# A two-block decoder kernel with its filling products of the zero tile taken out

### Which function is being tuned?

```python
def layer_norm(x, g, b):                       # first block, 4 times
    mu = jnp.mean(xf, axis=-1, keepdims=True)
    xc = xf - mu
    var = jnp.mean(xc * xc, axis=-1, keepdims=True)
    y = xc * lax.rsqrt(var + LN_EPS) * g + b

def rmsnorm(x, g):                             # second block
    y = xf * lax.rsqrt(jnp.mean(xf * xf, axis=-1, keepdims=True) + RMS_EPS)

def hier_moe(h, ...):                          # second block, once per layer
    g_idx = jnp.argmax(h @ grp_w + grp_b)      # 4 groups of 8 experts
    top_v, top_i = lax.top_k(e_logit of that group, 2)
    ... (silu(xblk @ w_gate[e]) * (xblk @ w_up[e])) @ w_down[e]   # summed by routing weight
```

### What does the change do?

`keep_busy` and all its calls are taken out. That is 5 + 4 products in each of `layer_norm` 0, 1 and 2 and 6 more in number 1 (33), 6 + 6 in each of the norms 2, 3, 4 and 5 (48), 8 in each of the two routings (16) and 10 in each of the two expert stages (20): 117 matmuls. The zero products that open an accumulation (in `layer_norm` 0 and 2, and in `combine`) stay. Nothing else is moved.

```diff
-            def keep_busy(n, bank_=5):
-
-                for _ in range(n):
-                    pe.matmul(T[:, bank_, :], zb[:, 0:P], zb[:, :], start=True, stop=True)
-
...
             def layer_norm(i):
                 ln_means(i)
-                keep_busy(5)
                 ln_vars(i)
                 if i % 2 == 0:
...
-                else:
-                    keep_busy(6)
                 ln_spread(i)
-                keep_busy(4, 1)
...
             def norm(r, k_tiles=KT, n=N2, sq=S1, off=0):
                 norm_sums(r, k_tiles, n, sq, off)
-                keep_busy(6)
                 norm_spread(r, n)
-                keep_busy(6)
...
                         ins.then_inc(full[u % 4], 1)
-                keep_busy(8)
                 pe.wait_ge(r["m_ready"], l + 1)
...
                 turn_hidden(tl, 0)
-                keep_busy(10, 3)
                 up(tl, 1, 3, second, tl + 1)
```

### What does the profiler show before the change?

One profiled execution on the slowest core, in us unless ns is written; L12 is line 12 of the kernel. 1 busy time (PEld: TensorE's weight loads), 2 busy tenths in 40 slices (PEclk: granted clock), 3 DMA queues, 4 the chain that ended last, 5 costly groups with the idle time before them and its releaser, 6 DMA issues. The chain is left out here.

```text
span 2243.5 us, 27812 instructions
## 1 busy us (share of the span) xinstructions
PE 2127.5 (95%) x10827; PEld 1369.3 (61%) x10827; DVE 867.3 (39%) x1880; ACT 361.2 (16%) x693; POOL 80.2 (4%) x84
## 2 busy tenths in 40 slices
PE   8999999999999999999999999999999898998896
PEld 7888887868888888555554444446647433333333
DVE  3376766234766669542111111123553311111112
ACT  2321112331111130220000000012122000000001
POOL 0000000000000010000000000010000000000000
PEclk9999999999999999999999999999999999999999
DMA  8656667332667675337999999995232699999995
GB/s 289 225 177 241 219 229 291 117 113 81 219 227 259 217 247 191 140 115 314 426 425 426 427 426 427 384 413 208 75 150 111 268 410 426 425 426 425 426 381 207
DMA packets 135462, 628.50 MB, mean 280 GB/s; under 512 B 8391, under 2 KB 14567, under 8 KB 101601
## 3 DMA queue, kind: packets, MB, share of 16 engines
q1 hardware_dynamic: 123024, 595.90, 66.9%
q0 software_dynamic: 10224, 27.19, 3.5%
q10 hardware_dynamic: 2144, 4.46, 0.5%
HBM read 606.41 MB, written 30.41 MB: 284 GB/s over the span
## 5 line engine op out<-in xcount | busy, mean ns | idle before, releaser
L782 PE MATMUL T<-ring,S 128*64 128x512 f32 x2112 | 484.8, 613 | 55.1 <-DMA ring<-in_exp_w_up 53.3
L782 PEld LDWEIGHTS T<-ring,S 128*64 128x64 f32 x2112 | 152.0, 141 | 341.5 <-issue 327.5
L664 PE MATMUL T<-X,ring 128*128 128x256 f32 x1536 | 337.6, 379 | 0.7 <-ACT X L1242 0.7
L664 PEld LDWEIGHTS T<-X,ring 128*128 128x128 f32 x1536 | 291.1, 190 | 40.5 <-issue 1.6
L1604 DVE SCALAR_TENSOR_TENSOR S<-ring,cs,S 128x512 f32<-128x512 f32 x336 | 229.4, 744 | 0.0
L813 PE MATMUL T<-ring,S 128*64 128x512 f32 x976 | 219.9, 592 | 0.0
L1845 DVE TENSOR_TENSOR S<-S,T 128x256 f32<-128x256 f32 x66 | 27.8, 421 | 446.9 <-ACT S L1327 446.9
L769 PE MATMUL T<-S 128*128 128x128 f32 x1600 | 187.5, 278 | 1.2 <-DVE S L1764 1.2
L769 PEld LDWEIGHTS T<-S 128*128 128x128 f32 x1600 | 184.5, 195 | 1.4 <-DVE S L1764 1.0
L672 PE MATMUL T<-S,ring 128*128 128x256 f32 x768 | 176.1, 382 | 9.6 <-DVE S L1632 9.6
L672 PEld LDWEIGHTS T<-S,ring 128*128 128x128 f32 x768 | 144.0, 190 | 43.0 <-DVE S L1632 24.5
(11 more groups left out here) (326 smaller groups left out, 1723.6 us busy)
## 6 DMA issues: line engine op xcount, KB each, us to landing
ring<-in_exp_w_gate SPq DMA_DIRECT2D x66, 2048.0 KB, 15.9
ring<-in_exp_w_up SPq DMA_DIRECT2D x66, 2048.0 KB, 23.7
ring<-in_exp_w_down SPq DMA_DIRECT2D x65, 2048.0 KB, 21.8
ring<-in_ffn_w_up SPq DMA_DIRECT2D x24, 2048.0 KB, 12.7
ring<-in_mod_w SPq DMA_DIRECT2D x24, 2048.0 KB, 8.0
ring<-in_ffn_w_down SPq DMA_DIRECT2D x12, 2048.0 KB, 7.9
y_rows<-zb POOLq DMA_DIRECT2D x4, 3072.0 KB, 26.1
ring<-in_kv_w SPq DMA_DIRECT2D x4, 2048.0 KB, 15.1
```

The costliest lines, as they stand in the source:

```text
L664: ins = pe.matmul(T[:, m % 2, h * S:(h + 1) * S], w[:, k, m * P:(m + 1) * P], x1[:, k, :], start=(k == 0), stop=(k == KT - 1))
L782: ins = pe.matmul(T[c * B:(c + 1) * B, s, :].rearrange("p (g n) -> p g n", g=2), xgT[:, k, s * B:(s + 1) * B], w[:, :, k * CH + c * 256:k ...
```

### How fast was the old version?

| | |
|---|---|
| median of 3 runs | 2241.81 us (2240.65 to 2242.3) |
| profiled execution | 2245.27 us, span 2243.5 us |
| TensorE busy (PE) | 2127.5 us, 95% |
| VectorE, ScalarE busy | 867.3 us (39%), 361.2 us (16%) |
| mean granted TensorE clock | 0.987 of full speed |
| DMA | 628.50 MB, mean 280 GB/s |
| filling products (L614) | 117, the first at 106.4, the last at 2229.6 us |

### What happened to the run time?

The kernel needs nearly the same time, 0.46% more.

| | before | after |
|---|---|---|
| median of 6 runs each | 2242.06 us (2239.92 to 2245.25) | 2251.4 us (2249.68 to 2256.72) |
| ratio, 95% interval | | 1.0046 [1.0036, 1.0057] |
| profiled execution, its span | 2245.27, 2243.5 us | 2254.46, 2252.7 us |
| mean granted TensorE clock | 0.987 | 0.976 |

What follows compares the result with a forecast made beforehand. It took TensorE as busiest but mostly waiting where the change acts, on VectorE, ScalarE and weights. A 6.4 us clock loss less a 1.5 us gain, about 5 us net, gave 2246.7 us, range 2240 to 2254.

Steps and rivals of the forecast that it cites:

- the direction: Whole kernel: slower without the fillers, chance 0.52; within 0.2% 0.42, faster 0.06.
- the size: Ten emptied stretches: 10 x 0.5 x 1.7 x 0.75 = 6.4 us lost, net of the gain about 5 us.
- the fillers lie in waits, not on the path: First layer norm wait grows from 0.36 to 1.44 us, last up's from 1.17 to 3.3 us; the first ends unchanged.
- little comes back where fillers outlasted VectorE: Final norm, the one before, second layer norm, head of first routing: about 0.36 us each, 1.5 us to gain.
- the clock is the price: Behind ten emptied waits of 1.4 to 3.3 us, TensorE's clock falls in about half, losing 1.7 us of work each.
- The strongest objection: Emptied waits: 1.4 us of waiting does not lower the clock at all; only 1.5 us come back, 2240.3 us.
- the work lost: Behind the emptied waits: ten places, half with a clock fall, 1.0 + 0.68 = 1.7 us of work each.
- The share that became time: Of the work lost at the low clock, part hides behind waits; factor 0.75.

### Why the direction was right and the size half of what came

**Main cause.** With the filling products gone TensorE idles 0.9 to 4.5 us at a time in the layer norms, norms, routings and in front of the last up products, its granted clock then falls from 1.00 (2.4 GHz) to 0.50 (1.2 GHz), and the real products behind those waits run at half speed for a while: the first 64 of the second feed-forward took 17.10 instead of 14.05 us, 16 router products 9.99 instead of 7.06 us. That made the kernel about 10 us slower (ratio 1.0046, 1.0036 to 1.0057). In the profile of the changed kernel the clock fell at all ten places that lost their fillers (three layer norms, three norms with products behind them, two routings, two last ups), in the profile before at none of them. With the layer norms' fillers alone put back the kernel took 1.0022 times the time before, with those of the norms and routings alone 1.0023, with those of the last up products alone 1.0052: the layer norms hold about half, the norms and routings about the other half, the last up products nothing that could be measured. With all 117 products in place but an eighth as wide it was still 1.0033 times (1.0020 to 1.0046), with the clock down at seven of the ten places, so having an instruction in the wait is not what the fillers gave.

**Right: the fillers lie in waits, not on the path.** The prediction added a filler's 0.216 us to the wait beside it and held that the wait would end at the same moment. So it came: 0.36 us became 1.44 us in the first layer norm, 1.17 us became 3.31 us in front of the first last up, and the next work began when ScalarE or the weights were ready.

**Right: little comes back where fillers outlasted VectorE.** It expected 0.36 us at each of four places, 1.5 us in all. In the final norm the spread now starts 0.06 us behind the reciprocal instead of 0.36 us. In the second layer norm the spread starts 1.36 us after the start of the last group of sums (388.40 - 387.04) instead of 1.67 us (387.58 - 385.91), and in the norm ahead of the second routing likewise 1.36 us (1738.69 - 1737.33) instead of 1.67 us (1730.42 - 1728.75), again 0.3 us each; in the second layer norm the gain was lost at once, since the spread itself ran at the lower clock and took 1.62 us for 1.00. At the head of the first routing it is under 0.1 us: the products that follow the fillers' place start 3.88 us after the last group ahead of it (1007.28 - 1003.40) instead of 3.96 us (996.02 - 992.06). That makes 1.0 us, not 1.5.

**Right: the clock is the price.** It read this from one wait of 1.97 us in the profile before, behind which 1.7 us of work were lost, and applied it to waits of 1.4 us. The strongest objection, that such waits leave the clock alone, would have given 2240.3 us and did not hold: in the first layer norm the stretch from 110 to 112 us had 0.50. That the one wait it read was followed by a fall at all was partly luck. That wait is untouched by the change and stands in all six traces (before, after, the four kernels with fillers put back) with 1.97 or 1.98 us, and the clock falls behind it in two of them, the kernel before and the one with the last ups' fillers put back.

The Trainium skill, on its page "TensorE: Matmul & The Clock Gate", section "Part 1: The HAM clock gate", says that the low level is the default and activity releases it. The traces agree in the level (0.50 and 1.00 in the rows) and in the direction: behind the ten filled waits 1.00 before the change, behind the same waits, empty, 0.50 after it.

**Half right: the size.** The sum was ten places x a half x 1.7 us x 0.75 = 6.4 us, less 1.5 us of gains, about 5 us. The term that was mis-sized is the work lost, 10 x 0.5 x 1.7 = 8.5 us. The profile after lost 27.3 us at these places: ten low stretches where five were expected, and 2.7 us in each and not 1.7, because the clock stayed down longer, up to 5.1 us of lost work in the third layer norm. Part of that is this one execution, which took 2254.46 us beside a median of 2251.4: in the three kernels with only some fillers put back the clock fell at 15 of the 20 places left empty. That is still more than the half that the prediction took. The share that became time was overstated in turn: about 10 of 27.3 us, 0.4 and not 0.75. The two errors partly cancelled, and to that extent the nearness of the forecast is luck. Two examples of what hid: the last up products of the first expert stage became 1.7 us longer, and the products behind the next step still began 18.24 us after their start, against 18.50 us with their fillers put back; and at the norm behind the first expert stage 3.4 us of work were lost while the shift between the traces stayed the same (+8.5 us ahead of it, +8.6 us behind), since the products there follow ScalarE's tiles as they come: behind the first product they waited 3.4 us for tiles in the trace before and 0.4 us in the one after.

**A reading of mine that fell.** Laid side by side, the two traces seemed to put nearly all of the loss into the layer norms, and that of the routings seemed to be given back in the expert stages. Putting back the fillers of norms and routings alone nevertheless returned half. One profile each way was not enough. The profile after happened to lose 10.2 us of work at the three layer norms; in the two kernels with other fillers put back, whose layer norms are just as empty, it was 5.1 us each, nothing at the first. And the profile before had a low clock at 1016 and at 1410 us where the one after had none, 1.7 us of work each time, which looked like time given back.

**Open.** How much one given wait costs differs between executions, and what decides it no run here shows. Behind the third layer norm, equally empty, 64 products took 17.10 us in the kernel without any fillers and 14.05 us in the ones with the fillers of norms and routings, or of the last ups, put back. The six runs of the changed kernel spread over 7.0 us (2249.68 to 2256.72), those of the kernel before over 5.3 us. Whether the narrow products gave a little back is open, since the intervals overlap. Norms and routings were not put back one by one, and which of the fillers within one layer norm would be enough was not tried.

### What carries over to other kernels?

Matmuls that compute nothing can pay where TensorE waits 1 to 3 us in a relay with other engines and dense products follow: price them by the granted clock behind the wait, not by their own time, and fill the wait with wide products, since the same number of narrow ones gave little or nothing back. They gave nothing in front of the last up products here, where the next step can wait for a transfer of its own; look for the wait that would swallow the loss before adding them. A loss of this kind varies from run to run, so several runs decide, and a shift table from one pair of traces can place it wrongly.

### What did the runs show of the hardware?

A wait shorter than the 1.97 us that the profile before showed can go ahead of a fall to 0.50: in the first layer norm of the changed kernel 1.44 us of waiting, then four groups of sums of 0.43 us with 0.17 us between them, and from 108 to 110 us the clock was already 0.73 on average. The length of one wait does not settle it: the wait of 1.97 or 1.98 us in the first expert stage, the same in all six traces, is followed by a fall in two, and in front of the first last up, with the fillers of norms and routings alone put back, TensorE waited 3.24 us and the up behind it took 7.09 us, as at 1.00. The clock came back while the products ran without a pause: in the third layer norm of the changed kernel dense products began at 543 us, ran at 0.50 through the stretch from 546 to 548 us and were at 1.00 from 550 us.

The same page of the Trainium skill says in the same section, of the first products of a kernel, that how many run slowly differs from run to run of one kernel. The runs here show the like in the middle of a kernel: 17.10 us in one kernel and 14.05 us in two others for the same 64 products behind the same empty wait.
